# Decay matrices masked by a select on GpSimd, and minus u built from two products

## What was changed

The mask leaves TensorE: after the exponentials GpSimd sets the masked half of the two diagonal blocks of each decay matrix to zero in place, with one `affine_select` for 256 columns, and VectorE waits for that. The first two bf16 parts of minus u now lie above each other on 128 partitions (`nu01`), so that one product with `sel`, which picks row r and row 64 + r, adds both; the third keeps its own product. Each D token has four products in place of eight, each IB token two in place of three. The two mask tiles and their set-up on GpSimd go; VectorE writes `sel` once at the start and one more copy in the gate computation.

```diff
-    T.mneg = [sb("mneg%d" % d, [128, 128], BF16) for d in range(2)]
+    T.sel = sb("sel", [128, 64], BF16)
...
         B.vo = at(tk, [6, 256], BF16)
         B.vx = at(tk + 3072, [6, 256], BF16)
         B.kx = at(tk + 6144, [2, 6, 256], BF16)
-    T.nu = [at(49152 + 512 * i, [256], BF16, 64) for i in range(3)]
+
+    T.nu01 = at(49152, [256], BF16)
+    T.nu1 = at(49664, [256], BF16, 64)
+    T.nu2 = at(50176, [256], BF16, 64)
     T.colo = at(50688, [7, 64])
     T.colx = at(52480, [7, 64])
     T.Cb = [at(54272 + 1032 * d, [2, 258], BF16) for d in range(2)]
...
-        "x", "xa", "xv", "dn", "s", "sd",
+        "x", "xa", "xv", "dn", "dm", "s", "sd",
...
     loads = {FILLS[last_fill(b - 4)]: b for b in range(4, 14)}
     for t in ORDER:
         kind = t[0]
+        if kind == "D":
+
+            u, h, d = t[1:]
+            G.wait_ge(S.xa, X_AT[t][1])
+            D = T.Dm[h % 2][:, 2 * u + d, :].rearrange("p (b n) -> p b n", b=3)[:, 0:3:2, :] if d == 0 else \
+                T.Dm[h % 2][:, 2 * u + d, :].rearrange("p (b n) -> p b n", b=3)[:, 1:3, :]
+            G.affine_select(D, D, [[0, 2], [1 - 2 * d, 128]], ALU.is_ge, 0.0, base=0, channel_multiplier=2 * d - 1).then_inc(S.dm, 1)
         if kind == "F" and t[1:] == ("av", 0, 0):
 
             G.wait_ge(S.av, ATOK.index(("AV", 2, 2)) + 1)
...
 def pool_program(k):
     nc, T, S, I = k.nc, k.T, k.S, k.I
     G, ch = nc.gpsimd, k.vp
-    G.memset(T.mneg[0][:], 0.0).then_inc(S.pch, 1)
-    G.memset(T.mneg[1][:], 0.0).then_inc(S.pch, 1)
     G.memset(T.idf[:], 1.0).then_inc(S.pch, 1)
     G.memset(T.onesf[:], 1.0).then_inc(S.pconst, 1)
-    G.wait_ge(S.pch, 3)
+    G.wait_ge(S.pch, 1)
     G.affine_select(T.idf[:], T.idf[:], [[-1, 128]], ALU.is_equal, 0.0, base=0, channel_multiplier=1).then_inc(S.pconst, 1)
-
-    G.affine_select(T.mneg[0][:], T.mneg[0][:], [[1, 128]], ALU.is_ge, NEG, base=0, channel_multiplier=-1).then_inc(S.pconst, 1)
-    G.affine_select(T.mneg[1][:], T.mneg[1][:], [[-1, 128]], ALU.is_ge, NEG, base=0, channel_multiplier=1).then_inc(S.pconst, 1)
 
     for b in range(4):
         G.dma_start(out=T.gT[:, b * 4096:(b + 1) * 4096], in_=I["w_ada"][b]).then_inc(S.aw0[b], 16)
...
     inst.then_inc(done, 1)
 
 
-def pe_rows_out(k, out, r, t0, n, stop):
+def pe_rows_out(k, out, r, t0, n):
 
     T, E = k.T, k.nc.tensor
-    for i in range(3):
-        inst = E.matmul(out, T.idb[0:64, r:r + 1].to_broadcast([64, 128]), T.nu[i][:, t0:t0 + n], start=(i == 0), stop=stop and i == 2)
-    return inst
+    E.matmul(out, T.sel[:, r:r + 1].to_broadcast([128, 128]), T.nu01[:, t0:t0 + n], start=True, stop=False)
+    return E.matmul(out, T.idb[0:64, r:r + 1].to_broadcast([64, 128]), T.nu2[:, t0:t0 + n], start=False, stop=True)
 
 
 def pe_mixer(k):
...
             u, h, d = t[1:]
             ps = x_bank(k, t).bitcast(F32)
             r = row(u, h, d)
-            E.wait_ge(S.g_nu, 1)
-
-            pe_rows_out(k, ps[:, 0:256], r, 0, 256, False)
-            E.matmul(ps[:, d * 128:(d + 1) * 128], T.idb[:], T.mneg[d][:], start=False, stop=True)
-            pe_rows_out(k, ps[:, 256:384], r, (1 - d) * 128, 128, False)
-            E.matmul(ps[:, 256:384], T.idb[:], T.mneg[d][:], start=False, stop=True).then_inc(S.x, 1)
+            E.wait_ge(S.g_nu, 2)
+
+            pe_rows_out(k, ps[:, 0:256], r, 0, 256)
+            pe_rows_out(k, ps[:, 256:384], r, (1 - d) * 128, 128).then_inc(S.x, 1)
         elif kind == "IB":
             h, d = t[1:]
             ps = x_bank(k, t).bitcast(F32)
-            E.wait_ge(S.g_nu, 1)
-            pe_rows_out(k, ps[:, 0:256], row(2, h, d), 0, 256, True).then_inc(S.x, 1)
+            E.wait_ge(S.g_nu, 2)
+            pe_rows_out(k, ps[:, 0:256], row(2, h, d), 0, 256).then_inc(S.x, 1)
         elif kind == "S":
             u, h = t[1:]
             i = STOK.index(t)
...
     ch.wait()
     V.scalar_tensor_tensor(out=T.g1[:, 5:6], in0=T.g1[:, 4:5], scalar=-1.0, in1=T.g1[:, 8:9], op0=ALU.mult, op1=ALU.subtract).then_inc(S.g_ao, 1)
 
-    ch.inc(V.tensor_scalar(T.nu[0][:], U, -1.0, None, ALU.mult))
+    ch.inc(V.tensor_scalar(T.nu01[0:64, :], U, -1.0, None, ALU.mult))
     ch.wait()
-    ch.inc(V.scalar_tensor_tensor(out=R, in0=U, scalar=-1.0, in1=T.nu[0][:], op0=ALU.mult, op1=ALU.subtract))
+    ch.inc(V.scalar_tensor_tensor(out=R, in0=U, scalar=-1.0, in1=T.nu01[0:64, :], op0=ALU.mult, op1=ALU.subtract))
     ch.wait()
-    ch.inc(V.tensor_copy(T.nu[1][:], R))
+    ch.inc(V.tensor_copy(T.nu1, R))
     ch.wait()
-    V.tensor_tensor(T.nu[2][:], R, T.nu[1][:], ALU.subtract).then_inc(S.g_nu, 1)
+    V.tensor_copy(T.nu01[64:128, :], T.nu1).then_inc(S.g_nu, 1)
+    V.tensor_tensor(T.nu2, R, T.nu1, ALU.subtract).then_inc(S.g_nu, 1)
 
 
 def dve_fill(k, u):
...
             u, h = t[1:]
             i = STOK.index(t)
             V.wait_ge(S.s, i + 1)
-            V.wait_ge(S.xa, X_AT[("D", u, h, 1)][1])
+            V.wait_ge(S.dm, 6 * h + 2 * u + 2)
             if h:
                 V.wait_ge(S.av, ATOK.index(("AV", u, h - 1)) + 1)
             D = T.Dm[h % 2]
...
     nc, T, S = k.nc, k.T, k.S
     V, ch = nc.vector, k.vv
     V.memset(T.eps[:], EPS).then_inc(S.vconst, 1)
-    V.wait_ge(S.pconst, 4)
+    V.wait_ge(S.pconst, 2)
     V.tensor_copy(T.idb[:], T.idf[:]).then_inc(S.vconst, 1)
     V.tensor_copy(T.onesb[:], T.onesf[:]).then_inc(S.vconst, 1)
+    V.wait_ge(S.vconst, 3)
+    ch.inc(V.tensor_tensor(T.sel[:], T.idb[:, 0:64], T.idb[:, 64:128], ALU.add))
     for g in range(3):
         dve_norm_scale(k, g, g, False)
     V.wait_ge(S.ada, 1)
```

More of the change, by code:

```diff
@@ L22 @@
 BIG = 3.0e4
-NEG = -1.0e30
 LAM_INIT = 0.8 - 0.6 * math.exp(-0.3 * 0)
```

## The computation

```python
b = jnp.cumsum(fc, axis=-1)                      # log forget gates
log_d = jnp.where(tril, b[..., :, None] - b[..., None, :] + ic[..., None, :], -jnp.inf)
a = b + m[..., None]
m_t = jnp.maximum(a, jnp.max(log_d, axis=-1))
dmat = jnp.exp(log_d - m_t[..., None])
inter = jnp.exp(a - m_t)
s = jnp.einsum('bhtd,bhsd->bhts', qc, kc) * dmat
num = jnp.einsum('bhts,bhsv->bhtv', s, vc) + inter[..., None] * jnp.einsum('bhtd,bhdv->bhtv', qc, C)
den = jnp.sum(s, axis=-1) + inter * jnp.einsum('bhtd,bhd->bht', qc, n)
h = num / jnp.maximum(jnp.abs(den), jnp.exp(-m_t))[..., None]
```

## Baseline

| what | before |
|---|---|
| median of 3 runs | 1269.46 us (1268.4 to 1423.45) |
| the profiled execution | 1268.41 us, its span 1267.3 us (core 5, the slowest; the cores 1246.7 to 1267.3) |
| busy over the span | PE 1114.7 us (88%), DVE 462.9 (37%), ACT 386.5 (30%), POOL 76.5 (6%) |
| PE busy in 540 to 590, 590 to 640, 640 to 690, 690 to 745 us | 44.22, 46.83, 46.73, 41.41 us |
| granted clock in the same stretches | 0.80, 0.97, 1.00, 0.87 |
| DVE, ACT, POOL busy in 540 to 745 us | 85.7, 76.0, 6.1 us |
| chain that ended last, share of the span | PE 69%, DMA 12%, ACT 7%, DVE 5%, issue 5%, POOL 1% |

### One profiled run, no edit

The page is one execution under the profiler, slowest core; times in us unless marked ns, Lnnn a source line. Parts: engine busy times, 40 slices in busy tenths (PEclk is TensorE's granted clock), DMA queues, the critical chain, the costliest instruction groups (busy, mean ns, idle before and its releaser), DMA issues.

```text
span 1267.3 us, 19973 instructions; the slowest of 8 cores (1246.7 to 1267.3 us)
## 1 busy us (share of the span) xinstructions
PE 1114.7 (88%) x7006; PEld 607.0 (48%) x7006; DVE 462.9 (37%) x1008; ACT 386.5 (30%) x822; POOL 76.5 (6%) x141
## 2 busy tenths in 40 slices
PE   1399999999999969899999858888877999989998
PEld 0144444444444425554665534555544458646565
DVE  1331213311112545532543545656643335312211
ACT  2311110011111233334334246776654113311100
POOL 2001000000100010000000011111011000100000
PEclk8599999999999989987999879999976999989999
DMA  9972992054983024222043072200044904994211
GB/s 199 207 127 37 159 173 38 1 80 87 155 152 67 1 41 82 38 67 59 26 101 75 27 126 60 46 31 25 11 74 93 176 1 72 171 184 77 48 39 63
DMA packets 30451, 104.46 MB, mean 82 GB/s; under 512 B 7892, under 2 KB 17236, under 8 KB 21780
## 3 DMA queue, kind: packets, MB, share of 16 engines
q0 software_dynamic: 15920, 81.60, 38.2%
q1 hardware_dynamic: 14436, 21.59, 5.5%
HBM read 173.22 MB, written 11.55 MB: 146 GB/s over the span
## 4 chain that ended last, share of the span: by engine, by line
PE 69%; DMA 12%; ACT 7%; DVE 5%; issue 5%; POOL 1%; ACTq 0%; SPq 0%; DVEq 0%; POOLq 0%
PE ps L829 13%; PE ps L907 9%; PE ps L1016 8%; PE ps L946 7%; PE ps L1323 7%; DMA wring<-f1w 6%; PE ps L966 5%; PE ps L1005 4%; DMA arena<-w_ada 4%; PE ps L1000 3%; PE ps L1259 3%; DMA wring<-f2w 2%; ACT arena L1609 2%; PE pst L1056 2%; PE ps L1337 2%
## 5 line engine op out<-in xcount | busy, mean ns | idle before, releaser
L829 PE MATMUL ps<-hh,wring 128*128 128x512 bf16 x1056 | 232.9, 381 | 12.9 <-DVE hh L1686 9.6
L1719 DVE TENSOR_TENSOR arena<-arena,ps 128x512 bf16<-128x512 f32 (+1 forms) x110 | 69.6, 634 | 299.7 <-PE ps L829 210.1
L829 PEld LDWEIGHTS ps<-hh,wring 128*128 128x128 bf16 x1056 | 102.0, 98 | 141.4 <-issue 22.3
L1410 ACT ACTIVATE arena<-ps 128x512 f32<-128x512 f32 (+1 forms) x110 | 60.9, 555 | 320.8 <-PE ps L829 226.6
L1016 PE MATMUL ps<-hh,wring 128*128 128x512 bf16 (+1 forms) x704 | 140.4, 349 | 4.0 <-ACT arena L1440 2.4
L946 PE MATMUL ps<-hh,wring 128*128 128x512 bf16 (+1 forms) x704 | 117.5, 330 | 6.0 <-DMA wring<-f2w 5.1
L907 PE MATMUL ps<-arena 128*128 128x512 bf16 x528 | 114.8, 379 | 0.0
L1016 PEld LDWEIGHTS ps<-hh,wring 128*128 128x128 bf16 x704 | 66.2, 99 | 63.2 <-issue 17.6
L946 PEld LDWEIGHTS ps<-hh,wring 128*128 128x128 bf16 x704 | 69.1, 98 | 53.8 <-issue 10.0
L907 PEld LDWEIGHTS ps<-arena 128*128 128x128 bf16 x528 | 51.4, 98 | 62.1 <-issue 0.4
L1005 PE MATMUL ps<-wring,hh 128*128 128x256 bf16 x576 | 68.6, 273 | 0.1
(11 more groups left out here) (240 smaller groups left out, 1299.1 us busy)
## 6 DMA issues: line engine op xcount, KB each, us to landing
arena<-w_ada POOLq DMA_DIRECT2D x18, 1024.0 KB, 17.6
wring<-w_ml POOLq DMA_DIRECT2D x14, 1024.0 KB, 9.4
wring<-f1w POOLq DMA_DIRECT2D x8, 1024.0 KB, 39.6
wring<-f2w POOLq DMA_DIRECT2D x8, 1024.0 KB, 13.8
arena<-w_mg POOLq DMA_DIRECT2D x6, 1024.0 KB, 24.9
arena<-f1w POOLq DMA_DIRECT2D x8, 704.0 KB, 20.6
arena<-f2w POOLq DMA_DIRECT2D x4, 1408.0 KB, 27.1
nC<-stage SPq DMA_DIRECT2D x16, 256.0 KB, 2.2
```

Of the source, the lines that this page charges most:

```text
L829: inst = E.matmul(ps[:, 0:n], wv[:, kc, j * 128:(j + 1) * 128], T.hh[:, g, kc, 0:n], start=(kc == 0), stop=(kc == KC - 1))
L1410: A.activation(out=T.sil[idx % 2][:, 0:n], in_=T.ps[2 * (idx % 3)][:, 0:n], func=AF.Silu).then_inc(S.sil, 1)
L1719: V.tensor_tensor(dst, T.sil[idx % 2][:, 0:n], T.ps[2 * (idx % 3) + 1][:, 0:n], ALU.mult).then_inc(S.mul, 1)
```

## Expected

The prediction took TensorE as the limit in the stretch holding the change: 1,268.4 us, less about 13 us gross gain, plus 3 us for select and bank waits, gives 1,258.5 us, with a range of 1,250 to 1,267 us.

## Measured

Change in run time: -0.62%.

| what | before | after |
|---|---|---|
| median of 6 runs | 1310.22 us | 1260.09 us |
| ratio after to before | | 0.9938, 95% interval 0.9919 to 0.9957 |
| the profiled execution, its span | 1268.41 us, 1267.3 us | 1259.09 us, 1258.0 us |
| first to last instruction, medians of the two dies | 1254.5 and 1258.7 us | 1251.1 and 1255.0 us |

It is a gain of 7.9 us of 1269.5, by its interval 5.5 to 10.3: real, and less than the 10 us that the forecast's sum gives (13 less 3; from 1269.5 to 1,258.5 it is 11).

The account below looks back on a forecast made before the run.

Parts of the forecast that it names:

- the forecast's sum: Whole kernel: about 13 us gross gain less 3 us of new costs, from 1,268.4 to 1,258.5 us.
- The sign: Whole kernel: faster, 1,258.5 us against 1,268.4; chance 0.93 for within 2%, 0.03 for slower by over 2%.
- By count half of it goes, by columns 45%: 0.45 to 0.49 us a token, 11 to 12 us: TensorE, 24 decay tokens of 0.98 us: eight products become four, 1,408 columns become 768, saving 11 to 12 us.
- Three products to two, 0.14 us each for the eight inter-chunk tokens, 1.1 us: TensorE, inter-chunk factor: three products took 0.43 us; dropping one gives 0.14 us a token, 1.1 us together.
- TensorE as the limit, and what leaves its queue comes off the end nearly whole: TensorE, 540 to 745 us: busy 179.2 of 205 us, so removed products shorten the kernel nearly in full.
- The select costs 0.5 us and is waited for about once, 1 us: GpSimd, after the exponentials: 256-column select 0.5 us, 0.8 with handovers; VectorE rarely comes at once, so 1 us lost.
- 2 us of new waits for the two shared banks: TensorE: shorter tokens leave less time to empty the two banks they share with others, costing 2 us.
- GpSimd's weight loads go out nearly 1 us earlier, half of it counted as gained: GpSimd's start: two memsets and two selects go, first weight loads leave nearly 1 us earlier, half counted as gain.
- the 3 us for the select and the banks: Costs set against the gross gain: 1 us for VectorE awaiting the select, 2 us for TensorE's shared-bank waits.

## Looking back

### Why the prediction was wrong

The sign was right and the time, 1260.09 us, lies in the range of 1,250 to 1,267; but the gain was forecast too large: 13 us gross and 10 net, where 7.9 (5.5 to 10.3) was measured. In what follows a decay token is the group of products that spreads one row of minus u for one decay matrix, 24 in all, and the mixer stretch runs from the first decay product to the first product with a_blk; it holds all that was removed. The main cause of the outcome: TensorE pays about 0.1 us for each change between products of 64 and of 128 rows, and the change left the four changes of each decay token in place while it took out four products. It removed 640 columns a token, and those were all that it won: by the 0.60 us of a token's 1,408 columns 0.27 us, 6.5 us for 24, where the mixer stretch fell by 6.0. Padding the third part of minus u to 128 rows, so that no change is left, took the kernel from 1260 to 1251.23 us, and the mixer stretch from 183.8 to 170.9 us (to 172.8 and 172.9 on the cores with after's clock). Padding all three parts in the kernel before, with no product removed, shortened the stretch from 189.8 to 179.1 us.

- "By count half of it goes, by columns 45%: 0.45 to 0.49 us a token, 11 to 12 us": this step failed. It took 0.98 us a token and scaled all of it. A token of before holds 0.60 us of products (measured with all eight at 128 rows) and 0.38 us of changes; only the first part shrinks. In pairs the tokens went from 0.98 to 0.75 us each, alone from 0.93 to 0.73: 5.2 us for 24. The trace of before held the hint: three products of 256 columns took 0.43 us to the mask product behind them, while eight projections of 512 columns took 1.89 us, which is 0.12 for 256 columns and 0.35 for three times that.
- "Three products to two, 0.14 us each for the eight inter-chunk tokens, 1.1 us": failed by the same step. Three products of one row count followed by a change became two products of different row counts. Alone such a token went from 0.43 to 0.42 us, a pair from 0.76 to 0.85, a loss of 0.1 us together. The mask work apart, the new way of adding three parts was hardly a gain here.
- TensorE as the limit, and what leaves its queue comes off the end nearly whole: right. On one core the stretch shrank by 4.9 us and TensorE's busy time in it by 5.0.
- The select costs 0.5 us and is waited for about once, 1 us: right in its mechanism, and put too high. It takes 0.41 us, VectorE's one wait was 3.6 us where it had been 3.7, and without the select the stretch was no shorter (184.8 us against 183.8).
- 2 us of new waits for the two shared banks: too much. They grew from 2.3 to 2.8 us.
- GpSimd's weight loads go out nearly 1 us earlier, half of it counted as gained: wrong in size and in sign. They went out at 1.92 us, not 2.42, the first load of x then landed after 18.5 us and not 14.1 (on one core), ScalarE began at 21.1 us and not 16.2, and the first feed-forward product came 1.3 us later. With the old set-up put back all of these returned. At the end of the kernel the 1.3 us could not be told from its scatter.

In sum: 5.2 us from the decay tokens, less 0.1 from the inter-chunk tokens, some 0.1 us for each of the 23 entries from a 128-row product into 64-row products that before had stood ahead of them, 2.3 us, and less 0.5 of bank waits, make 6.9 us against the measured 6.0 of the mixer stretch, which scatters by 3 us between cores. The rest of the 7.9 us lies inside the interval. That the forecast time came within 2 us of the measured one was luck in part: the gross gain was put 5 to 7 us too high (13 against 7.4, less 1.3 for the later start), and the 3 us for the select and the banks 2.5 us too high, and the two errors offset each other.

The Trainium skill, "TensorEngine Tiling (Array Packing)", section "Key Properties", states that changing the tiling mode, not just the tile, drains TensorE; its section "Available Configurations" lists 64 rows and 128 rows as different row tilings. If the 64-row products here count as such a mode, a token that alternates pays each time. The trace agrees with that: 0.21 us against 0.11 for 256 columns, 0.16 against 0.06 for 128. The cost may also be the weight load that is no longer hidden, since the load takes 0.10 us and, at a change, the trace draws it at the start of its product and not ahead of it. No run told the two apart.

### What to carry to other kernels

Before costing a removed product by its share of a group's time, look at what the time from one start to the next holds: a product that shares its row count with its neighbours costs its columns, and each change of row count between 64 and 128 costs as much as another 256 columns (0.1 us at the full clock). Padding short operands with zero rows to 128, so that all products in a stream are alike, made TensorE's products no longer here and gained, by the ratios, about 10 and 12 us in two kernels, with no product removed. And an earlier issue of some loads can be a later landing of another: here the first work began 1.3 us later by it, though no run showed that in the whole time.

### What the runs showed of the hardware

A product with weights of 64 rows and one of 128 cost the same in a run of their own kind (0.11 us for 256 columns at the full clock); at each change, in either direction, 0.1 us is added. Issuing GpSimd's first loads, four of 1 MB at their head, half a microsecond earlier (1.92 against 2.42 us) moved the landing of a 2 MB load on SyncE's queue from 14.1 to 18.5 us after its issue on one core, and ScalarE's first read of it from 16.2 to 21.1 us in the median of eight. An `affine_select` takes 0.29 us for 128 columns and 0.41 for 256.
